# Gate and value chunks of the feed-forward stages as seven block products, with the sums on VectorE

### What does this kernel compute?

```python
# first model, layers 0 and 1 (D = 1024, FFN_DIM = 2816, 256 tokens)
h = rms_norm(x, norm_ffn[i]) * (1.0 + sc2) + sh2
x = x + g2 * conv_ffn(h, ffn_w_up[i], ffn_conv_w[i], ffn_conv_b[i], ffn_w_down[i])
# conv_ffn: up = h @ w_up (2 x 2816 columns); causal depthwise convolution of width 3 on all
# of them, plus bias; silu(gate half) * value half; @ w_down
...
# second model, layer 2: the convolution is on the gate half alone
u, v = jnp.split(h @ w_up[l], 2, axis=-1)
u = causal_depthwise_conv(u, conv_w[l], conv_b[l])
x = x + gate_f * ((jax.nn.silu(u) * v) @ w_down[l])
```

### Which lines change?

In all three layers the gate and value columns of chunks 2 to 21 are no longer multiplied directly. The gate and value weights, each split into the upper and lower half of the 1024 input channels, form a 2 x 2 block matrix, and the input, split into the same channel halves and into two halves of 128 tokens, another; their product is made with seven block products instead of eight (the Strassen-Winograd scheme). A block product is four products of 128 columns. VectorE makes four sums of weight blocks per step (1024 elements a partition each; one of them in place, in the value slot) and four sums of input blocks per layer (512 elements each). It also recombines the seven results of each chunk into SBUF, from where the convolution and, in layer 2, the last multiplication now read. ScalarE copies the first block result out of PSUM. To make room, several attention buffers, the sums and `oT` share storage.

```diff
+SEVEN = (0, 1, 2)
+HALF = KC // 2
...
-        att_work = sb("att_work", [P, 8, 384])
+        scratch = sb("scratch", [P, 6400])
+        att_work = scratch[:, 0:3072].rearrange("p (h n) -> p h n", h=8)
+        qT, kT, vtok = (scratch[:, 3072 + x * 2 * T:3072 + (x + 1) * 2 * T].rearrange("p (m t) -> p m t", m=2) for x in range(3))
+        qh = scratch[:, 4608:5632].rearrange("p (b e t) -> p b e t", b=2, e=2)
+        isc, work = scratch[:, 5632:6016], scratch[:, 6016:6400]
+        w_sum = [scratch[:, b * 3072:(b + 1) * 3072].rearrange("p (s k n) -> p s k n", s=3, k=HALF) for b in range(2)]
+        x_sum = oT.rearrange("p c t -> p (c t)").rearrange("p (s k n) -> p s k n", s=4, k=HALF)
...
+        def seventh(u, r, n=1):
+            return PS_flat[:, 2 * u * 512 + r * P:2 * u * 512 + (r + n) * P]
...
+                def up_seven(n, j_odd, g, gate_frees=None, by_chunk=False):
+                    u, cols = 2 + j_odd, slice(j_odd * P, j_odd * P + P)
+                    gate, val, ws = slot[g], slot[g + 1], w_sum[n % 2]
+                    def product(r, w, x, h_by_chunk=False):
+                        for k in range(HALF):
+                            if h_by_chunk:
+                                pe.wait_ge(h_ready, bk("h_ready").next())
+                            last = mm(seventh(u, r), w[:, k, cols], x[:, k, :], start=k == 0, stop=k == HALF - 1,
+                                      skip_group_check=True)
+                            if r == 0 and k == 0 and gate_frees is not None:
+                                last.then_inc(slot_used[gate_frees], 1)
+                        return last
+                    fill(u)
+                    product(0, gate[:, 0:HALF, :], hT[:, 0:HALF, 0:P], by_chunk)
+                    last = product(1, gate[:, HALF:KC, :], hT[:, HALF:KC, 0:P], by_chunk)
+                    if j_odd:
+                        last.then_inc(slot_used[g], 1)
+                    else:
+                        pe.wait_ge(w_sums_ready, bk("w_sums_ready").next())
+                        if n == 0:
+                            pe.wait_ge(x_sums_ready, bk("x_sums_ready").next())
+                    product(2, ws[:, 1, :, :], x_sum[:, 1, :, :])
+                    product(3, ws[:, 0, :, :], x_sum[:, 0, :, :]).then_inc(half_full[j_odd], 1)
+                    product(4, val[:, 0:HALF, :], x_sum[:, 2, :, :])
+                    last = product(5, ws[:, 2, :, :], hT[:, HALF:KC, P:T])
+                    if j_odd:
+                        last.then_inc(w_sums_used, 1)
+                    product(6, val[:, HALF:KC, :], x_sum[:, 3, :, :]).then_inc(unit_full[u], 1)
...
-                def step(g, old, first=False, vec=None):
+                def step(n, g, old, vec=None):
                     arrived(g)
                     arrived(g + 1)
-                    up(0, g, by_chunk=first)
+                    if l in SEVEN:
+                        up_seven(n, 0, g, by_chunk=n == 0)
+                    else:
+                        up(0, g, by_chunk=n == 0)
                     down(1, old).then_inc(act_used[1], 1)
-                    up(1, g, gate_frees=old + 2)
+                    if l in SEVEN:
+                        up_seven(n, 1, g, gate_frees=old + 2)
...
+                            act_e.wait_ge(half_full[odd], bk(f"half_full{odd}").next())
+                            act_e.activation(xg[:, 4 * odd + 3, P:T], seventh(2 + odd, 0), ACT.Copy)\
+                                .then_inc(first_ready[odd], 1)
...
+                def weight_sums(n):
+                    g, ws = 3 - 3 * (n % 2), w_sum[n % 2]
+                    for s in range(2):
+                        dve.wait_ge(slot_loaded[g + s], up_landed[l, n + 1][s])
+                    used = bk("w_sums_used")
+                    if used.n >= 2:
+                        dve.wait_ge(w_sums_used, used.value(1))
+                    used.next()
+                    gate, val = slot[g], slot[g + 1]
+                    link(dve.tensor_tensor(ws[:, 0, :, :], val[:, 0:HALF, :], val[:, HALF:KC, :], ALU.add))
+                    dve.tensor_tensor(val[:, 0:HALF, :], gate[:, 0:HALF, :], val[:, 0:HALF, :], ALU.subtract)
+                    link(dve.tensor_tensor(ws[:, 1, :, :], ws[:, 0, :, :], gate[:, 0:HALF, :], ALU.subtract))
+                    dve.tensor_tensor(ws[:, 2, :, :], gate[:, HALF:KC, :], ws[:, 1, :, :], ALU.subtract)\
+                        .then_inc(w_sums_ready, 1)
+                def input_sums():
+                    dve.wait_ge(h_ready, KC * (2 * l + 2))
+                    b11, b12, b21, b22 = (hT[:, k * HALF:(k + 1) * HALF, t * P:(t + 1) * P] for k in range(2) for t in range(2))
+                    link(dve.tensor_tensor(x_sum[:, 0, :, :], b12, b11, ALU.subtract))
+                    link(dve.tensor_tensor(x_sum[:, 1, :, :], b22, x_sum[:, 0, :, :], ALU.subtract))
+                    dve.tensor_tensor(x_sum[:, 2, :, :], b22, b12, ALU.subtract)
+                    dve.tensor_tensor(x_sum[:, 3, :, :], b21, x_sum[:, 1, :, :], ALU.subtract).then_inc(x_sums_ready, 1)
+                def collect(odd):
+                    u, r = 2 + odd, 4 * odd
+                    def pair(ap):
+                        return ap.rearrange("p (x t) -> p x t", x=2)
+                    u2, u43 = xg[:, r + 3, 0:P], pair(xg[:, r + 2, 0:T])
+                    c = bk(f"act_ready{odd}")
+                    dve.wait_ge(act_ready[odd], c.value())
+                    dve.wait_ge(first_ready[odd], bk(f"first_ready{odd}").next())
+                    link(dve.tensor_tensor(xg[:, r:r + 4:3, 0:P], pair(seventh(u, 1, 2)),
+                                           xg[:, r + 3, P:T].unsqueeze(1).to_broadcast([P, 2, P]), ALU.add))
+                    full(u)
+                    link(dve.tensor_tensor(u43, pair(seventh(u, 3, 2)), u2.unsqueeze(1).to_broadcast([P, 2, P]), ALU.add))
+                    c12_c21 = xg_flat[:, r * XW + P:r * XW + P + 2 * (XW - P)].rearrange("p (x t) -> p x t", x=2)[:, :, 0:P]
+                    dve.tensor_tensor(c12_c21, pair(seventh(u, 5, 2)), u43, ALU.add)
+                    dve.tensor_tensor(xg[:, r + 1, P:T], seventh(u, 3), xg[:, r + 2, P:T], ALU.add).then_inc(unit_read[u], 1)
+                    dve.wait_ge(unit_read[u], bk(f"unit_full{u}").value())
...
+                    collected = seven and g_ps is None
+                    if collected:
+                        collect(odd)
+                        g_ps, v_ps = xg[:, 4 * odd, 0:T], xg[:, 4 * odd + 1, 0:T]
...
                 sum_after_out()
+                if seven:
+                    weight_sums(0)
...
                         norm(1, range(2, KC))
+                        if seven:
+                            input_sums()
...
+                        if seven and odd == 0 and n < 9:
+                            weight_sums(n + 1)
```

More of the change, by code:

```diff
@@ L138, in build @@
         cc = sb("cc", [P, 4])
-        qT = sb("qT", [P, 2, T])
-        kT = sb("kT", [P, 2, T])
-        vtok = sb("vtok", [P, 2, T])
-        att_work = sb("att_work", [P, 8, 384])
+        scratch = sb("scratch", [P, 6400])
[5 more added lines that the diff above has]
+        x_sum = oT.rearrange("p c t -> p (c t)").rearrange("p (s k n) -> p s k n", s=4, k=HALF)
+        xg_flat = xg.rearrange("p c t -> p (c t)")
         shift_rows = att_work.rearrange("p h n -> p (h n)")[:, 0:2 * SLAB].rearrange("p (s n) -> p s n", s=2)
@@ L161, in build @@
         wi_tok = sb("wi_tok", [P, 2, IH])
-        isc = sb("isc", [P, 384])
-        work = sb("work", [P, 384])
         f_bias = sb("f_bias", [P, 2])
         top8 = sb("top8", [P, 2, 8])
-        qh = sb("qh", [P, 2, 2, T])
         qrs = sb("qrs", [P, 2, 2, 2])
@@ L203, in build @@
         PS = es.enter_context(nc.psum_tensor("PS", [P, 8, 512], F32))
+        PS_flat = PS.rearrange("p b n -> p (b n)")
+        def seventh(u, r, n=1):
+            return PS_flat[:, 2 * u * 512 + r * P:2 * u * 512 + (r + n) * P]
         unit_full = [sem(f"unit_full{u}") for u in range(4)]
@@ L283, in build @@
         out_stored = sem("out_stored", 16)
+        w_sums_ready = sem("w_sums_ready")
+        w_sums_used = sem("w_sums_used")
+        x_sums_ready = sem("x_sums_ready")
+        half_full = [sem(f"half_full{b}") for b in range(2)]
+        first_ready = [sem(f"first_ready{b}") for b in range(2)]
+        up_landed = {}
         def rows(ap):
@@ L374, in load @@
                 sp.dma_start(dst, src).then_inc(slot_loaded[s], 16)
+                return bk(f"slot_loaded{s}").next()
             def load_ada(l, n, ks=range(KC)):
@@ L394, in load_ffn_step @@
                 slot_free(g)
-                load(g, slot[g][:, :, :], kslab(w_up[l])[:, :, bass.ds(i * SLAB, SLAB)])
+                gate = load(g, slot[g][:, :, :], kslab(w_up[l])[:, :, bass.ds(i * SLAB, SLAB)])
                 slot_free(g + 1)
-                load(g + 1, slot[g + 1][:, :, :], kslab(w_up[l])[:, :, bass.ds(i * SLAB + FF, SLAB)])
```

(63 more changed lines are left out.)

### Where does the old version spend its time?

One profiled execution on the slowest core, in us unless ns is written; L12 is line 12 of the kernel. 1 busy time (PEld: TensorE's weight loads), 2 busy tenths in 40 slices (PEclk: granted clock), 3 DMA queues, 4 the chain that ended last, 5 costly groups with the idle time before them and its releaser, 6 DMA issues.

```text
span 1138.3 us, 13903 instructions
## 1 busy us (share of the span) xinstructions
PE 1117.0 (98%) x5685; PEld 958.2 (84%) x5685; DVE 564.9 (50%) x1093; ACT 256.9 (23%) x478; POOL 23.9 (2%) x83
## 2 busy tenths in 40 slices
PE   7899999999999999999999999999999999999997
PEld 5688888888888877888888888888889888888886
DVE  2477755655555748453555556476562331122113
ACT  3234332000000245663200000017334410000001
POOL 1000240000000000000000000000000000000000
PEclk9999999999999999999999999999999999999999
DMA  9899829869868462380987786764431454453521
GB/s 346 277 377 348 283 66 324 305 232 320 300 222 303 150 74 76 110 259 18 320 313 274 261 312 240 281 199 149 136 123 38 167 162 133 148 185 111 175 84 37
DMA packets 154592, 234.54 MB, mean 206 GB/s; under 512 B 8817, under 2 KB 126625, under 8 KB 154529
## 3 DMA queue, kind: packets, MB, share of 16 engines
q1 hardware_dynamic: 154172, 233.54, 60.6%
q10 hardware_dynamic: 357, 0.12, 0.0%
HBM read 232.19 MB, written 1.44 MB: 205 GB/s over the span
## 4 chain that ended last, share of the span: by engine, by line
PE 92%; DVE 4%; SPq 1%; ACT 1%; DMA 1%; issue 0%; DVEq 0%
PE PS L686 49%; PE PS L763 20%; PE PS L714 7%; PE PS L699 4%; PE PS L895 2%; PE PS L1157 1%; DMA ada_slot<-in_ada_w 1%; DVE ada_acc L1671 1%; PE PS L607 1%; SPq L383 1%; PE PS L1240 1%; DVE work L2006 1%; SPq L374 1%; PE PS L1099 1%; PE PS L1055 1%; DVE top L2005 1%
## 5 line engine op out<-in xcount | busy, mean ns | idle before, releaser
L686 PE MATMUL PS<-hT,slot 128*128 128x256 f32 x2672 | 589.5, 379 | 0.8 <-ACT hT L1344 0.8
L686 PEld LDWEIGHTS PS<-hT,slot 128*128 128x128 f32 x2672 | 506.9, 190 | 71.3 <-issue 2.9
L763 PE MATMUL PS<-act,slot 128*128 128x256 f32 x1056 | 238.7, 379 | 0.0
L763 PEld LDWEIGHTS PS<-act,slot 128*128 128x128 f32 x1056 | 200.1, 190 | 28.9 <-issue 1.6
L1799 DVE TENSOR_SCALAR ffn_work<-PS,pcol 128x256 f32<-128x256 f32 x100 | 50.7, 540 | 314.7 <-PE PS L686 314.5
L1379 ACT ACTIVATE ffn_work<-ffn_work 128x256 f32<-128x256 f32 x66 | 27.5, 417 | 612.6 <-DVE ffn_work L1809 612.6
L1671 DVE SCALAR_TENSOR_TENSOR ada_acc<-ada_slot,cond,ada_acc 128x1024 f32<-128x1024 f32 x119 | 152.4, 1281 | 5.3 <-DMA ada_slot<-in_ada_w 1.0
L714 PE MATMUL PS<-oT,slot 128*128 128x256 f32 x384 | 85.2, 380 | 0.0
L714 PEld LDWEIGHTS PS<-oT,slot 128*128 128x128 f32 x384 | 72.2, 190 | 10.7 <-issue 1.3
L699 PE MATMUL PS<-xg,slot 128*128 128x257 f32 (+1 forms) x256 | 57.6, 381 | 0.0
L699 PEld LDWEIGHTS PS<-xg,slot 128*128 128x128 f32 (+1 forms) x256 | 47.7, 187 | 8.1 <-issue 0.8
(11 more groups left out here) (290 smaller groups left out, 748.9 us busy)
## 6 DMA issues: line engine op xcount, KB each, us to landing
ada_slot<-in_ada_w SPq DMA_DIRECT2D x144, 512.0 KB, 8.2
slot<-in_ffn_w_up SPq DMA_DIRECT2D x44, 1024.0 KB, 11.4
slot<-in_ffn_w_down SPq DMA_DIRECT2D x22, 1024.0 KB, 4.9
slot<-in_w_up SPq DMA_DIRECT2D x22, 1024.0 KB, 5.1
slot<-in_sb_w_in SPq DMA_DIRECT2D x11, 1024.0 KB, 12.8
slot<-in_w_in SPq DMA_DIRECT2D x11, 1024.0 KB, 5.2
slot<-in_w_down SPq DMA_DIRECT2D x11, 1024.0 KB, 4.9
slot<-in_dsa_w_in SPq DMA_DIRECT2D x10, 1024.0 KB, 5.2
```

Of the source, the lines that this page charges most:

```text
L686: last = mm(PS[:, bank, half * T:half * T + T], slot[s][:, k, m * P:(m + 1) * P], x[:, k, :], start=k == 0, stop=k == KC - 1)
L763: last = mm(PS[:, c // 2, (c % 2) * T:(c % 2) * T + T], w[:, j_odd * D + c * P:j_odd * D + (c + 1) * P], act[:, j_odd, :], start=start and ...
```

### How long did it take before?

| | us |
|---|---|
| median of three runs | 1138.63 |
| lowest, highest | 1138.41, 1139.02 |
| span of the profiled execution | 1138.3 |
| PE busy | 1117.0 (98%) |
| PE weight loads busy | 958.2 (84%) |
| DVE busy | 564.9 (50%) |
| ACT busy | 256.9 (23%) |

### What did the forecast say?

TensorE was taken to set the time, with VectorE tying in the first two layers. Gains of 15 us (last layer) and 17 us (first two) less 12 us at stage edges: about -20 us, 1119 us, range 1098 to 1137 us.

### Did it help?

The edit saved 1.5% of the run time.

| | before | after |
|---|---|---|
| median, us | 1138.83 | 1121.01 |
| ratio to before (95% interval) | | 0.9845 (0.9831 to 0.9859) |
| span of the profiled execution, us | 1138.3 | 1119.3 |
| VectorE busy, us | 564.9 | 786.8 |

The account below looks back on a forecast made before the run.

Parts of the forecast that it names:

- the edges: Start and end of each layer's feed-forward stage: weight sums, input sums and recombination cost 4 us a layer, 12 us lost.
- 28 products of 128 columns: Up products of a chunk on TensorE: 56 records at about 0.11 us each, 6.2 us instead of 6.9.
- VectorE would tie with TensorE: Feed-forward of the first two layers: VectorE needs 9.6 us before waits, so 9.9 to 10.0 us a chunk, 17 us gained.
- The forecast's sum for VectorE: First two layers: convolution and product 2.8, next layer's modulation 3.0, added work 1.35 and 2.45, 9.6 us a chunk before waits.
- its base of 5.8 us: First two layers, before the change: VectorE needs about 5.8 us of each 10.36 us chunk, by its durations.
- the term on top: First two layers: waits lift a chunk from 9.6 us to 9.9 to 10.0 us.
- Layer 2: Last layer: VectorE's work grows from 1.9 to 5.7 us a chunk, hidden; 0.75 us x 20 chunks, 15 us gained.
- its strongest case against itself: VectorE, with semaphore waits and late weights, needs 11 us a chunk in two layers: 1161 us; slower had chance 0.12.
- The input sums ahead of the third block product: Stage edges: four sums of 512 elements on VectorE, 2.7 us, counted within the 4 us lost a layer.

### Why the time came out as forecast, though two steps did not

The forecast was 1119 us with a range of 1098 to 1137; the kernel took 1121.0 us, 17.8 less than before. The total was met by misses that cancel, which is luck: about 9 us more were gained in the steady part of layers 0 and 1 than forecast, 2 less in layer 2, and some 9 more were lost at the edges of the stages.

**The main cause of the gain: 28 products of 128 columns take 6.25 us where 16 of 256 took 6.91.** The forecast read 6.2 us from another place of the kernel where 32 records of 128 columns started 0.11 us apart. The trace after has 6.25 us for 56 records, 0.1116 us each. A chunk fell from 10.36 to 9.71 us, 0.65 us x 60 chunks = 39 us. The multiplications fell by an eighth, the time of the up products by 6.91 - 6.25 = 0.66 us, less than a tenth: 256 columns cost 0.2159 us a record, 128 more than half of that. The Trainium skill, FP8 and Floating Point Precision, section TensorE Precision Notes, says that true FP32 goes through the array in four passes. The Trainium skill, TensorE: Matmul & The Clock Gate, section Back-to-back issue gap, gives N / 2.4 + 2.5 ns at full clock as the gap of one product by itself, and about 81 ns at N = 128 for a stream in which each product loads its weights. The estimate from four passes and the first is 4 x 55.8 = 223 ns for a product of 128 columns; the trace has 6.25 us / 28 = 223 ns and agrees, though every product there loads new weights. With the second the estimate would be 324 ns, which the trace does not bear out. For 256 columns the estimate by the first is 437 ns and the trace has 6.91 us / 16 = 432.

**Step that missed: VectorE would tie with TensorE in layers 0 and 1, so that a chunk would take 9.9 to 10.0 us, 17 us gained.** A chunk took 9.71 us, TensorE's own time, in all three layers, so 0.65 us x 40 = 26 us were gained. (The forecast's own 0.4 us x 40 is 16.) The forecast's sum for VectorE was 9.6 us a chunk, and that was near: its base of 5.8 us fits, as VectorE was busy 11.84 us in a full step of two chunks before the change, and the added work made that 18.84, 3.5 us more a chunk where the forecast had 3.8. What failed is the term on top, 0.3 to 0.4 us a chunk for waits at the tie, which no row supported: with VectorE busy 18.84 us of a step of 19.41, TensorE did not wait. The near-tie itself was real. With two more sums of 1.22 us in 18 steps the kernel took 1156.4 us, 35 us more, VectorE was then busy 98%, and eight steps took 21.6 us in the mean. Less the 2.5 us of the two sums that is 19.1 us against TensorE's 19.4, so the change just fits.

Durations added up would have overstated VectorE's need: the 19 operations of that step before the change last 13.2 us together (5 x 1.28 for the modulation, 4 x 1.49 for the convolution, 2 x 0.42 for the product), and VectorE was busy 11.84. Operations without a wait between them overlap: two convolution operations of 0.54 us end 0.99 us after the first starts, and two of 0.41 us 0.73 us. The Trainium skill, VectorE: DVE Perf Modes, section The DRAIN you can't avoid, says that the next operation waits until the pipeline is empty, but that one that is not held starts earlier; the records here show the second.

**Layer 2: the path as forecast, the gain 2 us too high.** VectorE's added work stayed hidden (59.0 us busy of 97.1). The forecast had 15 us from a chunk of 9.6 us; the steady part gave 0.65 x 20 = 13 us. The 0.1 us is in the reading of the 128-column products: 3.5 us from the first to the last of 32 starts are 31 spacings of 0.113 us, 6.3 us for 56 records and not 6.2. With the seven products in layer 2 alone the kernel took 1126.55 us, 12.8 less than the kernel before beside it.

**Step that missed: the edges, 4 us a layer, 12 us in all.** They were some 20 us, and nearly all at the starts of two stages. In layer 0 TensorE waited 7.23 us for the first down products, which then took 5.12 us instead of 3.45: 8.9 us. In layer 1 it was 7.43 and 5.87 us, 9.8 us. Together 18.7 us. At the ends, where the recombination stands before the last down products, TensorE waited 0.7 us each in layers 0 and 1 and 0.2 us in layer 2; the start of layer 2 cost nothing.

**The main cause of that loss is a queue order; the added sums cost time only on top of it.** At the start of a stage VectorE now waits for the up weights of step 1 before it normalises the first chunk. In layers 0 and 1 these were asked for behind the down weights of step 0, whose slot the output projection frees last, so they left at 163.69 us and VectorE stood 7.94 us. With the up weights asked for first, and only the order of the loads changed, the kernel took 1102.97 us, 18.0 us less, and TensorE had no gap at the start. The 4.8 us of sums add to that wait: with the wait kept and these sums left out the stall was 2.39 instead of 7.23 us, and the time 1110.6 us. Before the change there were some 5.5 us of room at this place: VectorE idled 3.7 us, and its product was ready 1.8 us before TensorE used it. 7.9 + 4.8 us less that room is what TensorE waited. In layer 2 the same sums found their weights landed, since its output projection uses the slots in another order. The forecast named late weights only as part of its strongest case against itself, as a cost of every chunk; they cost nothing in the steady part and 18 us at two starts.

The input sums ahead of the third block product, which the forecast also counted, cost nothing: in the kernel with the other load order they ended 0.3 us before they were wanted.

The account of the two traces: 39 us gained in the steady part, 18.7 lost at two starts, about 2 at three ends, leaves 18.3 us, where the spans differ by 19.0; in the profiled execution the stage of layer 0 also began 0.9 us earlier than before, which no run explains. With the up weights asked for first, 39 less 2 leaves 37 us, and 36.3 were measured.

### What carries over to other kernels?

When an engine off the path gets new work, ask not only for its sum of busy time but what the first piece of that work waits for, and what stands behind it in the same in-order program: here four cheap sums waited for a load that nobody had needed early, and held back the normalisation that everybody needed. A load may sit late in a queue without harm until something early reads it, so look at which slot comes free last and what stands behind it. Sum an engine's need from its busy time in a steady stretch, not from durations, when the question is whether two engines tie; and a near tie costs nothing by itself as long as the sum stays below the other engine's time: here 0.3 us a step were enough. How much room is left is measured by adding a known piece of work.

### What did the runs show of the hardware that was not expected?

With the weight sums of step 1 left out and their wait kept, TensorE paused only 2.39 us at the start of layer 0's stage, and slow products followed all the same: 16 records of 256 columns took 5.38 us instead of 3.62, in both layers (5.38 us again behind 2.37 us), while pauses of 0.69 us at the ends of stages were followed by 3.72 us. Over the 28 us around layer 0's start the mean granted clock was 0.88 in the changed kernel (a pause of 7.23 us), 0.94 with the sums left out and 1.00 with the load order changed. Microsecond by microsecond, with the sums left out (PE, weight loads, DVE, ACT and POOL busy, PEclk, DMA share, GB/s):

```profile
178.00:179.00 1.00, 0.00 (x0) 0.00 (x0) 1.00 (x4) 0.72 (x2) 0.00 (x0) 1.00 1.03 410
179.00:180.00 1.00, 0.88 (x4) 0.84 (x5) 1.00 (x3) 0.78 (x3) 0.00 (x0) 1.00 1.02 406
181.00:182.00 1.00, 1.00 (x4) 0.81 (x3) 0.41 (x2) 0.91 (x3) 0.00 (x0) 0.50 0.99 395
184.00:185.00 1.00, 1.00 (x9) 0.95 (x8) 1.00 (x4) 0.00 (x0) 0.00 (x0) 1.00 1.09 349
```

The granted clock was still 1.00 in the pause, fell to 0.50 only after TensorE had started again at 179.12, and was back at 1.00 by 184. The Trainium skill, TensorE: Matmul & The Clock Gate, section Part 1: The HAM clock gate, gives two levels, 1.2 and 2.4 GHz, and the trace agrees: its granted clock stands at 1.00 or at half of that. So the price of a short stall was the stall and nearly 2 us more.
